# Second feed-forward part on unnormalised x times g, with the halves of each gate and up sum joined by two engines

## The diff under test

x is no longer normalised before the gate and up products: they run on x times g, which ScalarE and VectorE split during the output projection. The gate sum is multiplied by rs ahead of Silu, the up sum is left without it, and each output of the down projection is multiplied by rs before it is added to x. ScalarE copies the second half of each gate and up sum to SBUF, and VectorE adds it to the first half. The mean's products stand among the first gate and up products; the third of those tiles runs two steps behind.

```diff
-            def proj2_fresh(tags, src, ready, n0):
-                b = [take(t) for t in tags]
-                pe.wait_ge(w_lo, N_AT[tags[-1]] + 1)
-                for k in range(KD):
-                    pe.wait_ge(ready, n0 + k + 1)
-                    for j in range(len(tags)):
-                        ins = pair(b[j], tags[j], src, k, 0)
+            def proj2_fresh(tags, src, ready, n0, at, between):
+                b = {}
+                for step in range(KD + LAG):
+                    if step < KD:
+                        pe.wait_ge(ready, n0 + step + 1)
+                    for j, t in enumerate(tags):
+                        k = step - (LAG if j == len(tags) - 1 else 0)
+                        if not 0 <= k < KD:
+                            continue
+                        if k == 0:
+                            b[j] = take(t)
+                            pe.wait_ge(w_lo, N_AT[t] + 1)
+                        ins = pair(b[j], t, src, k, 0)
                         if k == KD - 1:
                             ins.then_inc(t_full, 1)
+                    if step == at:
+                        between()
...
-                    proj2_fresh(first[:3], xhl, xl_ready, 3 * KD)
+                    b = take(("mean", 3))
+                    proj2_fresh(first[:3], xhl, xl_ready, 3 * KD, 4, lambda: mean(3, b))
...
-            spin(14)
-            mean(3)
-            spin(9)
             ffn(1)
...
+            def second_half(key, j):
+                full(act, key)
+                nc.scalar.activation(tq[j][:, 0:NQ], ps[:, bank(key), NQ:2 * NQ], ACT.Copy).then_inc(half_out, 1)
...
+                    if l == 1:
+                        second_half(("G", l, ft), 0)
                     hi(h + AHEAD)
...
-                    freed(act, ("G", l, ft))
+                    if l == 0:
+                        freed(act, ("G", l, ft))
+                    else:
+                        act.wait_ge(g_ready, ft + 1)
                     nc.scalar.activation(sl[ft % 2][:, 0:n], t1[ft % 2][:, 0:n], ACT.Silu).then_inc(sl_ready, 1)
+                    if l == 1:
+                        second_half(("U", l, ft), 1)
                     hi(h + 1 + AHEAD)
...
-                        sum2(t1[ft % 2][:, 0:n], g)
+                        add_half(t1[ft % 2][:, 0:n], g, 0, 2 * ft + 1)
                     low(N_AT[g] + AHEAD)
+                    if l == 1:
+                        if ft == 0:
+                            dve.wait_ge(rs_ready, 4)
+                        freed(dve, g)
+                        nc.vector.tensor_tensor(t1[ft % 2][:, 0:n], t1[ft % 2][:, 0:n], rs[:, 0:n], ALU.mult).then_inc(g_ready, 1)
...
-                        sum2(t2[ft % 2][:, 0:n], u)
+                        add_half(t2[ft % 2][:, 0:n], u, 1, 2 * ft + 2)
...
+            def add_half(dst, key, j, count):
+                dve.wait_ge(half_out, count)
+                nc.vector.tensor_tensor(dst, ps[:, bank(key), 0:NQ], tq[j][:, 0:NQ], ALU.add).then_inc(free(key), 1)
...
+            def add_scaled(key, d):
+                sum2(t1[d % 2][:, 0:NQ], key)
+                freed(dve, key)
+                nc.vector.tensor_tensor(t2[d % 2][:, 0:NQ], t1[d % 2][:, 0:NQ], rs[:, 0:NQ], ALU.mult).then_inc(y_part, 1)
+                dve.wait_ge(y_part, d + 1)
+                nc.vector.tensor_tensor(x_of(3, d), x_of(3, d), t2[d % 2][:, 0:NQ], ALU.add).then_inc(y_ready, 1)
...
-                if d < KD - 1:
+                if d:
+                    x_low(3, d - 1)
+                if d < KD - 2:
                     low(N_AT["wo", d] + AHEAD)
...
-                nc.vector.scalar_tensor_tensor(xn[:, k, :], x_of(3, k), col(C_G["ffn1"] + k), rs[:, 0:NQ], ALU.mult, ALU.mult
-                                               ).then_inc(xn_ready, 1)
...
+            x_low(3, KD - 1)
+            for d in (KD - 2, KD - 1):
+                low(N_AT["wo", d] + AHEAD)
             ffn(1, NQ)
...
-                    add_own(("out", 1, d), d, y_part)
+                    add_scaled(("out", 1, d), d)
```

More of the change, by code:

```diff
@@ L61 @@
 BLOCKS = D // P
+LAG = 2
 def ffn_order(l):
@@ L164, in build @@
             ql = sb("ql", [P, KD, OWN], F32R, c)
-        with ExitStack() as c:
-            xn = sb("xn", [P, KD, NQ], F32, c)
         sb("x0_room", [P, KD * NE])
@@ L254, in build @@
             "xh_ready", "xl_ready", "sq_ready", "ss_ready", "rs_ready"))
-        x_part, y_part, q_sum, xn_ready = (sem(n) for n in ("x_part", "y_part", "q_sum", "xn_ready"))
+        x_part, y_part, q_sum, y_ready = (sem(n) for n in ("x_part", "y_part", "q_sum", "y_ready"))
+        g_ready, half_out = sem("g_ready"), sem("half_out")
         xs_dve, xs_act, xs_pool, dw_in = sem("xs_dve"), sem("xs_act"), sem("xs_pool"), [sem(f"dw_in{i}") for i in range(2)]
@@ L395, in proj2, with mean @@
                 ins.then_inc(t_full, 1)
-            def proj2_fresh(tags, src, ready, n0):
-                b = [take(t) for t in tags]
-                pe.wait_ge(w_lo, N_AT[tags[-1]] + 1)
-                for k in range(KD):
-                    pe.wait_ge(ready, n0 + k + 1)
-                    for j in range(len(tags)):
-                        ins = pair(b[j], tags[j], src, k, 0)
+            def proj2_fresh(tags, src, ready, n0, at, between):
[11 more added lines that the diff above has]
+                        ins = pair(b[j], t, src, k, 0)
                         if k == KD - 1:
                             ins.then_inc(t_full, 1)
-            def mean(e):
-                b = take(("mean", e))
+                    if step == at:
+                        between()
+            def mean(e, b=None):
+                b = take(("mean", e)) if b is None else b
                 w = N_OF[e]
@@ L651, in _ @@
             for d in range(KD):
-                freed(sp, ("out", 1, d))
+                sp.wait_ge(y_ready, d + 1)
                 sp.dma_start(y_d[:, d, :], x_of(3, d)).then_inc(out_done, 16)
@@ L858, in _ @@
             for d in range(KD):
-                if d < KD - 1:
+                if d < KD - 2:
                     hi(N_AT["wo", d] + AHEAD)
[L861 to L864, removed]
+                freed(act, ("wo", d))
+                nc.scalar.activation(xh[:, d, 0:NQ], x_of(3, d), ACT.Copy, scale=col(C_G["ffn1"] + d)).then_inc(xh_ready, 1)
+                if d % 2 == 1:
+                    if d == 1:
                         act.wait_ge(ss_ready, sums_done(2))
-                    nc.scalar.activation(sq[:, j, :, 0:NQ], x_pair(3, j), ACT.Square).then_inc(sq_ready, 1)
+                    nc.scalar.activation(sq[:, d // 2, :, 0:NQ], x_pair(3, d // 2), ACT.Square).then_inc(sq_ready, 1)
+            for d in (KD - 2, KD - 1):
+                hi(N_AT["wo", d] + AHEAD)
             factors(3)
[L868 to L871, removed]
             ffn(1, NQ)
```

## The program it belongs to

```python
def rms_norm(x, g):
    y = x * lax.rsqrt(jnp.mean(x * x, axis=-1, keepdims=True) + RMS_EPS)
    return y * g

def swiglu_ffn(h, w_gate, w_up, w_down):
    return (jax.nn.silu(h @ w_gate) * (h @ w_up)) @ w_down

# D_MODEL = 1024, D_FF = 2816
x = x + swiglu_ffn(rms_norm(x, g_ffn[i]), w_gate[i], w_up[i], w_down[i])
```

## Where the time went without the edit

| | us |
|---|---|
| median of 3 runs | 556.48 (554.52 to 624.1) |
| profiled execution | 554.13 |
| its span, slowest of 8 cores | 552.2 |
| TensorE matmul busy | 532.1 (96%) |
| VectorE busy | 408.8 (74%) |
| ScalarE busy | 312.0 (56%) |

### Its profile

One profiled execution on the slowest core, in us unless ns is written; L12 is line 12 of the kernel. 1 busy time (PEld: TensorE's weight loads), 2 busy tenths in 40 slices (PEclk: granted clock), 3 DMA queues, 4 the chain that ended last, 5 costly groups with the idle time before them and its releaser, 6 DMA issues.

```text
span 552.2 us, 10990 instructions; the slowest of 8 cores (543.8 to 552.2 us)
## 1 busy us (share of the span) xinstructions
PE 532.1 (96%) x4446; PEld 509.8 (92%) x4446; DVE 408.8 (74%) x729; ACT 312.0 (56%) x520; POOL 48.5 (9%) x80
## 2 busy tenths in 40 slices
PE   6989999798999999999999999978999999999998
PEld 6968887698999999999999999967999999999997
DVE  4677878669776777777555557996878999998662
ACT  6654545685644445445344457886447666666450
POOL 3132534203000000000001110000010000000000
PEclk8889999999999999999999999998999999999999
DMA  8945543306876656666665586300864888878870
GB/s 224 335 157 165 169 163 116 96 13 216 238 238 192 184 177 190 187 192 188 188 183 177 183 292 198 100 1 1 251 207 158 271 287 255 251 261 244 259 220 18
DMA packets 29889, 102.74 MB, mean 186 GB/s; under 512 B 3440, under 2 KB 5488, under 8 KB 29696
## 3 DMA queue, kind: packets, MB, share of 16 engines
q1 hardware_dynamic: 28512, 98.77, 57.5%
q10 hardware_dynamic: 1328, 3.29, 1.9%
HBM read 100.81 MB, written 1.46 MB: 185 GB/s over the span
## 4 chain that ended last, share of the span: by engine, by line
PE 89%; DVE 6%; ACT 2%; DMA 1%; issue 1%; SPq 0%; DVEq 0%; ACTq 0%
PE ps L334 78%; PE ps L477 5%; PE ps L465 2%; DMA x<-x_d 1%; DVE wlo L882 1%; DVE xs L913 1%; DVE sco L1121 1%; PE ps L414 1%; DVE ptl L1136 1%; PE ps L551 1%; PE ps L597 0%; ACT xhl L673 0%; ACT pth L840 0%; DVE sco L1131 0%; PE ps L577 0%
## 5 line engine op out<-in xcount | busy, mean ns | idle before, releaser
L882 DVE TENSOR_TENSOR wlo<-raw,whi 128x1024 fp32r<-128x1024 f32 x176 | 216.8, 1235 | 78.5 <-ACT whi L665 77.9
L665 ACT ACTIVATE whi<-raw 128x1024 fp32r<-128x1024 f32 x176 | 185.1, 1055 | 133.8 <-PE ps L334 126.0
L334 PE MATMUL ps<-xhl,whi 128*128 128x256 f32 (+3 forms) x1440 | 250.9, 307 | 3.6 <-ACT xhl L673 2.3
L334 PEld LDWEIGHTS ps<-xhl,whi 128*128 128x128 f32 x1440 | 209.7, 190 | 8.6 <-ACT xhl L673 3.8
L334 PE MATMUL ps<-xhl,wlo 128*128 128x160 f32 (+3 forms) x928 | 173.5, 266 | 0.0
L334 PEld LDWEIGHTS ps<-xhl,wlo 128*128 128x128 f32 x928 | 147.5, 192 | 0.0
L334 PE MATMUL ps<-hid,whi 128*128 128x256 f32 (+1 forms) x528 | 108.1, 303 | 0.0
L334 PE MATMUL ps<-hid,wlo 128*128 128x256 f32 (+1 forms) x352 | 91.7, 260 | 0.0
L334 PEld LDWEIGHTS ps<-hid,whi 128*128 128x128 f32 x528 | 87.1, 189 | 0.0
L334 PEld LDWEIGHTS ps<-hid,wlo 128*128 128x128 f32 x352 | 66.8, 190 | 0.0
L477 PE MATMUL ps<-xs,dw 128*32 128x256 f32 (+1 forms) x512 | 31.0, 396 | 3.6 <-DVE xs L913 3.6
(11 more groups left out here) (158 smaller groups left out, 496.2 us busy)
## 6 DMA issues: line engine op xcount, KB each, us to landing
raw<-w_d SPq DMA_DIRECT2D x176, 512.0 KB, 4.6
dw<-dw_d SPq DMA_DIRECT2D x8, 512.0 KB, 5.1
bias<-bias_d ACTq DMA_DIRECT2D x1, 2048.0 KB, 10.1
x<-x_d SPq DMA_DIRECT2D x4, 286.0 KB, 7.3
y_d<-x SPq DMA_DIRECT2D x8, 80.0 KB, 3.7
sbias<-sbias_d ACTq DMA_DIRECT2D x1, 320.0 KB, 6.7
conv_d<-st SPq DMA_DIRECT2D x1, 240.0 KB, 2.2
small<-small_d SPq DMA_DIRECT2D x1, 209.0 KB, 10.1
```

Of the source, the lines that this page charges most:

```text
L334: return nc.tensor.matmul(o, w[:, wc], src, start=start, stop=stop)
L665: nc.scalar.activation(whi[wslot(n)][:], raw[n % RAW][:], ACT.Copy).then_inc(w_hi, 1)
L882: nc.vector.tensor_tensor(wlo[wslot(n)][:], raw[n % RAW][:], f(whi[wslot(n)][:]), ALU.subtract).then_inc(w_lo, 1)
```

## On the chip

New time over old: 1.0164, so slower.

| | before | after |
|---|---|---|
| median, us | 556.76 (4 runs: 554.52 to 557.04, and 624.1) | 564.93 (4 runs, 564.39 to 565.33) |
| profiled execution, us | 554.13 | 565.33 |
| its span, slowest core, us | 552.2 | 563.5 |
| VectorE busy, us | 408.8 | 408.8 |
| ScalarE busy, us | 312.0 | 316.2 |

The changed kernel takes 1.0164 times the time of the kernel before, 95% interval 1.014 to 1.0188. The run of the kernel before at 624.1 us, 12% above its others, is not in this ratio, which is not the quotient of the two medians. VectorE's busy time is the same to the tenth.

What follows compares the result with a forecast made beforehand. TensorE set the end before; a 4.7 us loop against its 4.17 us a pair was to take over. 111.4 us to the last hidden half, 40.1 of matmuls and tail 1.1: 8 us later, plus 1.5 for clock; 566.0 us, range 557.0 to 576.0.

Steps and rivals of the forecast that it cites:

- loop of waits: Gate and up pairs: multiply, Silu, ScalarE copies and VectorE subtractions wait in a ring, 4.7 us a pair against TensorE's 4.17.
- VectorE's load: Gate and up products: 0.484 us reduces become 0.32 us adds and a multiply is added, so busy time hardly moves.
- The gain: Between output projection and first gate products: dummy products and the bare mean leave, saving about 5.2 us.
- the first multiply: First multiply by rs in the gate products: about 9.3 us after the output projection's end at 405.73.
- 21 turns: Gate and up pairs: 21 passes through the ring of waits, together 98.7 us.
- the last hidden half: End of the gate and up products: 3.4 us more until the half that the down projection's first output needs.
- the rest of the down projection: Down projection: 308 matmuls stand behind its first output's wait, 40.1 us.
- a lower clock: TensorE idles some us before the down projection can go on, which may lower its clock: 1.5 us more, a guess.
- the tail: After the last matmul: 1.1 us, against 0.7 before.
- the copy of the up half: ScalarE, behind Silu in each gate and up pair: 0.22 us of the 4.7 us pair.
- the two handoffs between the engines: Gate and up pairs: passing work between engines, 0.1 us of the 4.7 us pair.

## Looking back

### Why the prediction was right about the cause, and where its terms were off

The prediction was 566.0 us; measured were 564.93.

**The main cause.** The change makes the kernel 1.6% slower because it puts ScalarE and VectorE into a loop of waits of 4.61 us for each gate and up pair, where TensorE needs 4.17. The prediction named this loop. The multiply by rs stands behind a weight subtraction on VectorE; Silu waits for it; behind Silu on ScalarE stand the copy of the up half and the copy of the next weight; and VectorE's next subtraction waits for that. With nothing changed but the multiply moved ahead of the subtraction, a pair took 4.16 us and the kernel 0.994 (0.9913 to 0.9967) of the time before, instead of 1.0164. With only the weight copy moved ahead of Silu, a pair took 4.36 us and the kernel 1.0064 of it. In the changed kernel the weight copy never passes the Silu ahead of it, though Silu waited for the multiply 22 times, 38.6 us in all. The Trainium skill says in "PSUM — Partial Sum Buffer", Engine vs sequencer instructions, that the queues of ScalarE and VectorE are strictly first in, first out. The traces agree.

**VectorE's load.** The prediction said that its busy time would hardly move, the shorter adds paying for the multiply. It was 408.8 us before and after. VectorE's work was therefore not what grew; its waits were: from 440 to 500 us it was idle for 4.2 us in the kernel before and for 11.6 in the changed one. Without ScalarE's copies, with the old reduces in their place, a pair took 4.59 us and the kernel 1.0178 of the time before: the copies were not the cause.

**The gain.** The prediction said that 5.2 us of dummy products go between the output projection and the first gate products. On the kernel with the multiply moved ahead (549.42 us), putting the dummy products and the mean back there gave 555.11 us: 4.7 us more by the ratios, 5.7 by the medians, so that step held. Of this gain 3.3 us (0.6%) were left against the kernel before, since the kernel with both put back took 1.4 us more than the kernel before; 0.5 of this is the longer tail behind the last matmul (1.2 us instead of 0.7), and the rest no run explains. In the changed kernel's slowest core 1.0 us was lost again, as TensorE waited there for the last but one add of the output projection; VectorE was late with it, having waited 0.85 us for a weight. Of the other seven cores one had such a wait of 1.0 us, the rest of at most 0.3.

**The sum,** counted from the output projection's end to the end of the slowest core's work: the first multiply 10.2 us after it (9.3 predicted; 9.1 on another core, where that wait of 1.0 was missing); 21 turns 96.8 us (98.7 predicted, 4.7 a turn); from the last multiply to the last hidden half 3.3 (3.4); the rest of the down projection, 310 matmuls, 43.3 (40.1 for 308, and 1.5 for a lower clock); the tail 1.2 (1.1). Unrounded they make 154.9 us, predicted 154.1, against 144.5 before.

**The terms that were off.** The turn was put 0.09 us too long, 2 us over 21 turns: its terms came to 4.68 and were rounded up, the copy of the up half takes 0.18 us from start to start instead of 0.22, and the two handoffs between the engines 0.05 together instead of 0.1. The clock's cost was a guess of 1.5 us, and on the slowest core it was 2.9: TensorE waited 3.3 us for the last hidden half, the granted clock fell, and 310 matmuls took 43.33 us instead of 40.4 at 0.130 each. The first multiply came 0.9 us late, by the wait for the add. These errors nearly cancel, so it was luck that the total came out closer than its terms. The kernel's time adds more luck: 9.5 us over the 556.48 of the kernel before were predicted, the ratio says 9.1 (7.8 to 10.5), and the two profiled executions, which the terms above are read from, lie 11.2 apart.

**What it had not said.** How TensorE would be held: not by late weights but at the PSUM banks. Of the 9 us that 21 longer turns cost it, 6.9 are 35 waits of at most 0.2 us before weight loads, for VectorE's adds, which free the banks. These left its matmul busy time at 59.71 us of the 60 from 440 to 500 us, while the matmuls done there fell from 465 to 419.

### What to carry to other kernels

When a small instruction is put between two engines that hand work to each other, write down the turn that closes (who waits for whom, with the durations from start to start) and compare it with the bounding engine's time for the same unit of work; equal busy times say nothing of it. An instruction that another engine waits for belongs ahead of the long one on its queue: here the same multiply, moved ahead of a 1.23 us subtraction, turned 1.6% slower into 0.6% faster.

### What the runs showed of the hardware

The granted clock of TensorE around its one long wait in the changed kernel, on the slowest core (stretch, length, busy us and count of PE, PEld, DVE, ACT, POOL, then granted clock, DMA share, GB/s):

```profile
514.00:517.00 3.00, 0.06 (x1) 0.06 (x1) 2.11 (x4) 2.97 (x6) 0.00 (x0) 0.87 0.80 250
517.00:519.00 2.00, 2.00 (x9) 2.00 (x9) 0.99 (x1) 2.00 (x3) 0.00 (x0) 0.50 0.65 195
...
521.00:523.00 2.00, 2.00 (x10) 2.00 (x10) 1.60 (x3) 0.40 (x1) 0.00 (x0) 0.50 0.71 201
523.00:525.00 2.00, 2.00 (x17) 2.00 (x16) 1.23 (x1) 0.67 (x2) 0.00 (x0) 0.99 0.85 317
```

After a wait of 3.3 us, TensorE ran at the lower of its two levels (0.50, that is 1.2 of 2.4 GHz) from 517 to 523 us while it was fully busy, and at the upper one again from 523. Nine to eleven matmuls fit into 2 us there, 17 afterwards. The kernel with the weight copy ahead of Silu waited 2.7 us at the same place, and there too the stretches that followed were granted 0.50. In the changed kernel all eight cores had the wait of 3.3 us. Behind it the 310 matmuls took 43.3 us on three cores and 42.1 on five, against 40.4 at 0.130 us each, so the same wait cost another 2.9 us on some cores and 1.7 on the others; no run shows why they differ.

Cores differ without any wait, too: in the kernel before, the 1056 matmuls in a row took 135.7 us on four cores and 137.5 on the other four, at a granted clock of 1.00 on a core of either kind. A difference of 1% between two single cores need not come from a change.
